# Moving a head's mean subtraction from the value rows to the mixed head output

**Trace summary.** The page is one execution under the profiler, slowest core; times in us unless marked ns, Lnnn a source line. Parts: engine busy times, 40 slices in busy tenths (PEclk is TensorE's granted clock), DMA queues, the critical chain, the costliest instruction groups (busy, mean ns, idle before and its releaser), DMA issues.

```text
span 1275.3 us, 22787 instructions
## 1 busy us (share of the span) xinstructions
PE 1197.5 (94%) x9252; PEld 1113.0 (87%) x9252; DVE 871.0 (68%) x1383; ACT 605.5 (47%) x936; POOL 197.5 (15%) x145
## 2 busy tenths in 40 slices
PE   5699899999999999989999899999989789999996
PEld 2477689888888999989999899999979778999996
DVE  1789855458689867654368888664578986876644
ACT  3423345456666355541353354454455555445433
POOL 0333200000000000002000412210006951122000
PEclk9799989999999999999999999999999889999999
DMA  9565312214222346450345445455523213555550
GB/s 387 209 274 218 147 52 100 100 67 164 102 100 100 132 166 241 168 198 1 133 165 187 145 152 197 180 188 178 196 100 133 100 67 133 179 186 195 172 192 34
DMA packets 27476, 195.59 MB, mean 153 GB/s; under 512 B 3192, under 2 KB 3328, under 8 KB 3968
## 3 DMA queue, kind: packets, MB, share of 16 engines
q1 hardware_dynamic: 26496, 191.90, 41.8%
q10 hardware_dynamic: 896, 2.50, 0.6%
HBM read 193.33 MB, written 1.05 MB: 152 GB/s over the span
## 4 chain that ended last, share of the span: by engine, by line
PE 82%; DVE 10%; ACT 4%; issue 1%; POOL 0%; ACTq 0%; DVEq 0%
PE ps L445 24%; PE ps L446 23%; PE ps L447 23%; DVE acc L2211 3%; PE ps L729 2%; PE ps L470 2%; DVE w_lo L1591 2%; PE ps L554 1%; PE ps L716 1%; PE ps L485 1%; DVE xconv L1695 1%; ACT x_hi L1304 1%; ACT w_hi L1005 1%; PE ps L613 1%; PE ps L772 1%
## 5 line engine op out<-in xcount | busy, mean ns | idle before, releaser
L1591 DVE TENSOR_TENSOR w_lo<-ring,w_hi 128x1024 fp32r<-128x1024 f32 x282 | 350.3, 1261 | 174.5 <-ACT w_hi L1005 167.4
L1005 ACT ACTIVATE w_hi<-ring 128x1024 fp32r<-128x1024 f32 x304 | 315.9, 1054 | 310.0 <-PE ps L447 228.1
L445 PE MATMUL ps<-x_hi,w_hi 128*128 128x258 f32 (+1 forms) x1216 | 346.5, 285 | 7.6 <-DVE x_lo L1942 4.1
L446 PE MATMUL ps<-x_lo,w_hi 128*128 128x258 f32 (+1 forms) x1216 | 344.1, 283 | 0.0
L447 PE MATMUL ps<-x_hi,w_lo 128*128 128x258 f32 (+1 forms) x1216 | 343.6, 283 | 0.0
L445 PEld LDWEIGHTS ps<-x_hi,w_hi 128*128 128x128 f32 x1216 | 230.8, 190 | 11.0 <-issue 10.8
L446 PEld LDWEIGHTS ps<-x_lo,w_hi 128*128 128x128 f32 x1216 | 231.3, 190 | 0.1
L447 PEld LDWEIGHTS ps<-x_hi,w_lo 128*128 128x128 f32 x1216 | 230.8, 190 | 0.0
L445 PE MATMUL ps<-g_hi,w_hi 128*128 128x256 f32 x608 | 171.1, 281 | 3.0 <-POOL g_lo L1535 1.7
L447 PE MATMUL ps<-g_hi,w_lo 128*128 128x256 f32 x608 | 170.4, 280 | 0.0
L446 PE MATMUL ps<-g_lo,w_hi 128*128 128x256 f32 x608 | 170.4, 280 | 0.0
(11 more groups left out here) (350 smaller groups left out, 1985.7 us busy)
## 6 DMA issues: line engine op xcount, KB each, us to landing
ring<-in_weights SPq DMA_DIRECT2D x156, 1024.0 KB, 4.8
o_sb<-in_weights SPq DMA_DIRECT2D x10, 1024.0 KB, 6.8
ada_room<-in_weights SPq DMA_DIRECT2D x10, 1024.0 KB, 7.1
V<-in_weights SPq DMA_DIRECT2D x3, 1024.0 KB, 22.5
dft<-in_dft ACTq DMA_DIRECT2D x1, 1026.0 KB, 7.1
X<-in_x SPq DMA_DIRECT2D x1, 1024.0 KB, 5.1
ctx_room<-in_ctx SPq DMA_DIRECT2D x1, 1024.0 KB, 7.5
xconv<-in_weights SPq DMA_DIRECT2D x1, 1024.0 KB, 28.0
```

What stands on the lines that cost most here:

```text
L445: mm(dst, w_h, x_h, start=start, stop=False, skip_group_check=True)
L446: mm(dst, w_h, x_l, start=False, stop=False, skip_group_check=True)
L1005: do(w_hi[:, q % 2, part], ring[:, q % RING, part], ACT.Copy).then_inc(S("hi_ready"), 1)
L1591: v.tensor_tensor(w_lo[:, q % 2, part], ring[:, q % RING, part], w_hi[:, q % 2, part], ALU.subtract).then_inc(S("lo_ready"), 1)
```

**Starting point.**

- median of 3 runs: 1277.96 us (1277.09 to 1278.53)
- the profiled execution's own time: 1277.09 us
- its span in the trace: 1275.3 us
- busy: TensorE / VectorE / ScalarE: 1197.5 / 871.0 / 605.5 us
- chain that ended last: PE 82%, DVE 10%, ACT 4%
- mean granted TensorE clock: 0.978

**Computes.**

```python
scores = jnp.einsum('bhjd,bhsd->bhjs', qc, kc) * w_intra
num = jnp.einsum('bhjs,bhsd->bhjd', scores, vc) + ...
out = num / jnp.maximum(jnp.abs(den), jnp.exp(-m_new))[..., None]
...
def mlstm_output(hsum, o_pre, z, xconv, ln_w, skip, w_out, dtype):
    hh = hsum.transpose(0, 2, 1, 3)
    mu = jnp.mean(hh, axis=-1, keepdims=True)
    var = jnp.mean(jnp.square(hh - mu), axis=-1, keepdims=True)
    hn = ((hh - mu) * lax.rsqrt(var + EPS)).reshape(b, n, D_INNER) * ln_w.astype(jnp.float32)
    hn = jax.nn.sigmoid(o_pre.astype(jnp.float32)) * hn
    y = (hn.astype(dtype) + skip * xconv) * jax.nn.silu(z)
    return y @ w_out
```

**Patch.** Before, ScalarE summed each value row while moving it, and VectorE scaled the sum and subtracted it from the row, 128 tokens at a time, four times for each head. The change removes that. Instead TensorE forms each mixed head's mean over channels with a column sum (`head_mean`, four matmuls with the matrix of ones) after the first half slot that follows the mixing; VectorE subtracts it from the whole head (`centre`), and ScalarE squares the head after that.

```diff
             def mix_values(hd):
                 pe.wait_ge(S("probs_ready"), hd + 1)
-                pe.wait_ge(S("values_centred"), 4 * hd + 4)
...
+            def head_mean(hd):
+                pe.wait_ge(S("heads_moved"), hd + 1)
+                if hd:
+                    pe.wait_ge(S("head_root"), hd)
+                column_sum(ps[:, 3, 0:SEQ], ones_h[:, :], lambda k: work(2 * (hd % 2))[:, k, :], HC, None,
+                           S("head_mean"))
+
             def head_var(hd):
                 pe.wait_ge(S("head_squares"), hd + 1)
-                if hd:
-                    pe.wait_ge(S("head_root"), hd)
                 column_sum(ps[:, 3, SEQ:2 * SEQ], ones_h[:, :], lambda k: work(3)[:, k, :], HC, None,
                            S("head_var"))
...
                 mix_values(n)
-                halves(at + 3, at + 6)
+                halves(at + 3, at + 4)
+                head_mean(n)
+                halves(at + 4, at + 6)
                 head_var(n)
...
                 for t in range(4):
                     act.wait_ge(S("v_turned"), 4 * hd + t + 1)
-                    if hd:
-                        act.wait_ge(S("values_centred"), 4 * hd - 3 + t)
-                    do(V[:, HC * hd + t, :], ps[:, t, :], ACT.Copy, accum_out=value_mean[:, t:t + 1])\
-                        .then_inc(S("v_moved"), 1)
+                    do(V[:, HC * hd + t, :], ps[:, t, :], ACT.Copy).then_inc(S("v_moved"), 1)
...
             def squares(hd):
-                act.wait_ge(S("heads_moved"), hd + 1)
+                act.wait_ge(S("head_centred"), hd + 1)
...
-                for t in range(4):
-                    dve.wait_ge(S("v_moved"), 4 * hd + t + 1)
-                    chain.step(v.tensor_scalar(value_mean[:, t:t + 1], value_mean[:, t:t + 1], 1.0 / DH, None, ALU.mult))
-                    chain.join()
-                    a = V[:, HC * hd + t, :]
-                    v.tensor_scalar(a, a, value_mean[:, t:t + 1], None, ALU.subtract).then_inc(S("values_centred"), 1)
...
+            def centre(hd):
+                dve.wait_ge(S("head_mean"), hd + 1)
+                a = work(2 * (hd % 2))
+                v.tensor_tensor(a, a, wide(ps[:, 3, 0:SEQ], HC), ALU.subtract).then_inc(S("head_centred"), 1)
...
             def finish_head(hd):
...
-                dve.wait_ge(S("heads_moved"), hd + 1)
...
                 if n + 1 < HEADS:
                     weigh_scores(n + 1)
+                centre(n)
                 if n:
                     rest_of_y(n - 1)
```

More of the change, by code:

```diff
@@ L237, in program @@
         gate_fold = sa("gate_fold", (P, 16))
-        value_mean = sa("value_mean", (P, 4))
         wexp = [wexp2[:, b] for b in range(2)]
```

**After the run.** Slower: a run takes 0.52% more time than it did.

The change makes the kernel slower: 1283.22 us (median of 6 runs, 1281.9 to 1285.13) against 1277.53 us for the kernel before in the same comparison. These two medians are 5.7 us apart. The ratio of the times, which isn't the quotient of these two medians, is 1.0052 with a 95% interval of 1.0038 to 1.0066: 6.6 us more, with 4.9 to 8.4 us in the interval.

What follows compares the result with a forecast made beforehand. The prediction took TensorE to set the pace both where work is removed and where it is added: 1277.96 us before, plus 6.9 us for four column sums, with zero for removed work and no wait, gave 1284.9 us, range 1283.2 to 1287.0.

Steps and rivals of the forecast that it cites:

- The step that the work taken away is worth nothing: Building the values: TensorE sets the pace, so removing 10.1 us from VectorE and 3.4 us from ScalarE counts as zero.
- The rival: Values' stage: the 10.1 us of VectorE work taken away was on the path, giving 1274.8 us; chance of faster 0.03.
- The step that a sum costs its full 1.73 us: Heads' stretch: each mean's column sum costs TensorE 1.73 us like the variance, 6.9 us for four heads.
- The step that the round trip is hidden: Between mean and variance: about 2.5 us of subtraction and square fit in two half slots, 5.75 us; no wait counted.

**Why the prediction was right.**

The change moved the subtraction of each head's mean. Before, VectorE took it from the 16 tiles of values while they were built; now TensorE sums each mixed head over its channels, VectorE subtracts that mean, and ScalarE squares the result.

**The main cause.** The kernel became 0.52% slower (ratio 1.0052, 1.0038 to 1.0066) because TensorE executes four more column sums of 1.73 us, 6.9 us in all, in a stretch where it had no idle time. With the four sums alone added to the kernel before, and nothing reading them, it took 1.0051 times as long (1.0027 to 1.0074). With everything of the change but the sums it took 0.9998 times as long (0.9987 to 1.0009). Between the first head's denominators and the same matmul behind the last head the traces show 137.29 us before, 144.15 us after, 144.14 us with the sums alone and 137.28 us without them.

**The step that the work taken away is worth nothing: it held.** The forecast read this from TensorE being busy for all 96.00 us of the stage that builds the values, so that 10.1 us less on VectorE and 3.4 us less on ScalarE would free only spare time. Both sizes were too large, which cost nothing here: VectorE's busy time in that stage fell by 9.0 us (51.36 to 42.36) and ScalarE's by 1.4 us (47.67 to 46.25). The forecast added up durations of single instructions, and those overlap: in the kernel before, each accumulator read starts about 0.1 us before the move that it belongs to has ended. With the centring removed and nothing put in its place the kernel took 1.0012 times as long (0.9999 to 1.0024), and that stage took 94.23 us as before. The rival, that this work lay on the path and the time would fall to 1274.8 us, is out.

**The step that a sum costs its full 1.73 us: it held.** The price was taken from the variance, the same product over a tile of the same shape, and the sums for the mean show 1.73 us each on the chain. They use fp32 operands: four matmuls of 128x256 take 1.73 us, 0.433 us each (the profile records each as two), where a half slot's fp32r matmuls of the same output follow each other at 0.12 us, so one such sum costs as much TensorE time as 14 of those. In "FP8 and Floating Point Precision", section "TensorE Precision Notes", the Trainium skill says that true fp32 takes four passes through the array. An estimate by that, four times the 0.12 us, is 0.48 us; the 0.433 us measured here are 10% less.

**The step that the round trip is hidden: it held, with room.** The forecast put about 2.5 us of subtraction and square against two half slots of 5.75 us. The changed kernel's trace shows 2.42 us from the end of the mean's sum to the end of the square in the second head, and in all four heads the square ended 3.3 to 3.4 us ahead of the variance's sum. The subtraction took 1.22 us, as priced from a neighbouring operation on the same tile. The forecast saw VectorE as the tightest engine; in the third head it still waited 3.04 us for the next head's denominators, against 2.60 us before the change. With the sum for the mean put right ahead of the variance, so that no half slot covered the round trip, TensorE stood for 2.46 us in each of the first three heads and 2.40 us in the last, and the one run took 1300.58 us. The two half slots keep these 9.8 us off the path, and with them a stretch of lower TensorE clock behind three of the four waits (last section).

**The total.** The forecast was 1284.9 us, and the median of six runs was 1283.22 us, 0.02 us above the lower end of the range, 1283.2 us. The sum of the terms isn't at fault: the stretch grew by 6.86 us for 6.9 forecast. But that the median fell just inside the range is luck. The range was too tight below and not worked out from the spread between runs: the six spread from 1281.9 to 1285.1 us, and the kernel before, 1277.96 us in the three runs that the forecast started from, took 1277.53 us in the six of the comparison. Parts that no edit touches shift as well: across the six traces here the values' first turning starts anywhere from 177.6 to 180.6 us. What moves that start stays open.

**What to carry to other kernels.**

Price moved work by the engine that receives it: on an engine that is busy for the whole of a stretch it costs its full duration, however much time it frees on engines that had some to spare. A round trip through two other engines costs nothing while other matmuls cover it, so put independent work between its ends and check in the trace when the last step of it is done. To compare two traces whose starts differ, measure between the same two instructions instead of by the span.

**What the runs showed of the hardware that was not expected.**

An uncovered wait cost more than its length. With the sum for the mean put right ahead of the variance, TensorE idled for 2.46 us in the first head while VectorE subtracted and ScalarE squared. The granted clock in the 4.5 us behind that wait was 0.62 on average, and the column sum there took 3.68 us instead of 1.73. The clock was 0.62 behind three of the four such waits, and each time nearly 2 us were lost to it on top of the wait. Behind the fourth, of 2.4 us, the clock stayed at 1.00, and the sum took 1.99 us in the timeline, where one without a wait before it has 1.89. Why the fourth kept its clock stays open, and all four are from one run.
